# Latent attention: the scores of two heads in one interlude, the rotary parts as two strips of 64 rows, the values one tile later

### Which function is being tuned?

```python
q = jnp.einsum("bsr,rhd->bshd", rmsnorm(c_q, g_q_a), w_uq)        # 192 per head: 128 plain, 64 rotary
q = jnp.concatenate([q[..., :128], rope(q[..., 128:], positions)], axis=-1)
kv = jnp.einsum("bsr,rhd->bshd", rmsnorm(c_kv, g_kv_a), w_ukv)
k_nope, v = kv[..., :128], kv[..., 128:]
k_pe = rope(k_pe[:, :, None, :], positions)                        # one rotary key for all heads
k = concatenate([k_nope, broadcast(k_pe)], axis=-1)
s = einsum(q, k) * 192 ** -0.5 ; s = where(causal, s, -inf)
o = einsum(softmax(s), v)
```

### What does the change do?

- `scores` is called for even heads only and does two heads, h and h + 1: for each block of queries the two plain products, then the two rotary products, each with the 64 rows that are not zero (rows 0 to 63 for the first head, 64 to 127 for the second). The first head goes to bank 5, the second to bank 4. It comes at i = 0 and i = 6. `s_ready` goes up by two at its end.
- `values` comes at min(3k + 7, 15) instead of 3k + 6. In the order of the calls it stands before `probsT` of the next head.
- On DVE, the reciprocal (now `soft_sum`) stays in step min(3k + 7, 15), and the two products of `soft_out` go to min(3k + 8, 15).
- PE waits, before the transposes of the rotated queries into bank 4, for `s_max` of the whole group before.

```diff
-                st.link(V.scalar_tensor_tensor(sc[:], ps[:, 5, 0:384], ...
+                st.link(V.scalar_tensor_tensor(sc[:], ps[:, 5 - h % 2, 0:384], ...
...
-            def soft_out(h):
+            def soft_sum(h):
                 q = h % 2
                 dve.wait_ge(p_ready, 2 * h + 2)
                 if h:
                     dve.wait_ge(o_out, 2 * h)
-                st.link(V.reciprocal(stat[:, 148:150], stat[:, 34 + 4 * q:36 + 4 * q]))
+                st.step(V.reciprocal(stat[:, 148:150], stat[:, 34 + 4 * q:36 + 4 * q]))
+
+            def soft_out(h):
+                st.wait()
                 dve.wait_ge(o_ready, h + 1)
...
-                    if i == min(3 * k + 7, 15):
+                    if i == min(3 * k + 8, 15):
+                        if k == GROUP - 1:
+                            soft_sum(GROUP * r + k)
                         soft_out(GROUP * r + k)
+                    if i == 3 * k + 7:
+                        soft_sum(GROUP * r + k)
...
-                parts = ((qT[:, i], kT[:, i]), (qrT[:, i // 2], KP2[:, i % 2]))
                 for q, (c0, w) in enumerate(((0, P), (P, S))):
-                    for n, (a, b) in enumerate(parts):
-                        mm = PE_.matmul(ps[:, 5, c0:c0 + w], a[:, q * P:(q + 1) * P], b[:, 0:w],
-                                        start=n == 0, stop=n == 1)
-                mm.then_inc(s_ready, 1)
+                    qs = slice(q * P, (q + 1) * P)
+                    for k in range(2):
+                        PE_.matmul(ps[:, 5 - k, c0:c0 + w], qT[:, i + k, qs], kT[:, i + k, 0:w], start=True, stop=False)
+                    for k in range(2):
+                        rows = slice(ROPE * k, ROPE * k + ROPE)
+                        mm = PE_.matmul(ps[:, 5 - k, c0:c0 + w], qrT[rows, i // 2, qs], KP2[rows, k, 0:w],
+                                        start=False, stop=True)
+                mm.then_inc(s_ready, 2)
...
-                    if i == 3 * k:
+                    if k % 2 == 0 and i == 3 * k:
                         scores(GROUP * r + k)
                     if i == 3 * k + 4:
                         probsT(GROUP * r + k)
-                    if i == 3 * k + 6:
+                    if i == min(3 * k + 7, 15):
                         values(GROUP * r + k)
...
                             pe.wait_ge(m_tv, r)
+                            if r:
+                                pe.wait_ge(s_max, GROUP * r)
```

More of the change, by code:

```diff
@@ L1475, in soft_in @@
                     dve.wait_ge(p_ready, 2 * h)
-                st.link(V.scalar_tensor_tensor(sc[:], ps[:, 5, 0:384], float(NOPE + ROPE) ** -0.5, K("mask"),
+                st.link(V.scalar_tensor_tensor(sc[:], ps[:, 5 - h % 2, 0:384], float(NOPE + ROPE) ** -0.5, K("mask"),
                                                ALU.mult, ALU.add))
```

### Where does the old version spend its time?

One profiled execution on the slowest core, in us unless ns is written; L12 is line 12 of the kernel. 1 busy time (PEld: TensorE's weight loads), 2 busy tenths in 40 slices (PEclk: granted clock), 3 DMA queues, 4 the chain that ended last, 5 costly groups with the idle time before them and its releaser, 6 DMA issues.

```text
span 3590.2 us, 50766 instructions
## 1 busy us (share of the span) xinstructions
PE 3572.4 (100%) x17779; PEld 3010.2 (84%) x17779; DVE 2692.1 (75%) x3502; ACT 1783.8 (50%) x2146; POOL 147.9 (4%) x213
## 2 busy tenths in 40 slices
PE   9999999999999999999999999999999999999999
PEld 7898888888888888888888888878888888888887
DVE  5654567668997877777788887799986667667668
ACT  5554444544444444444444445557764555555544
POOL 4000000000000000000000000010000000000000
PEclk9999999999999999999999999999999999999999
DMA  7546658766667989898987786755556565666654
GB/s 256 170 159 201 192 179 279 270 199 222 206 223 301 356 296 336 296 336 296 336 299 281 278 278 220 183 181 172 168 172 217 171 204 183 194 191 186 193 188 146
DMA packets 211073, 826.99 MB, mean 230 GB/s; under 512 B 24017, under 2 KB 25297, under 8 KB 197089
## 3 DMA queue, kind: packets, MB, share of 16 engines
q1 hardware_dynamic: 177904, 640.23, 54.9%
q10 hardware_dynamic: 15264, 102.99, 7.6%
q0 software_dynamic: 17744, 81.59, 6.2%
HBM read 786.43 MB, written 38.29 MB: 230 GB/s over the span
## 4 chain that ended last, share of the span: by engine, by line
PE 94%; DVE 3%; DMA 1%; issue 1%; ACT 0%; POOL 0%; SPq 0%; ACTq 0%; DVEq 0%; POOLq 0%
PE ps L2495 24%; PE ps L2497 24%; PE ps L2496 24%; PE ps L3160 9%; PE ps L3164 5%; PE ps L2851 2%; PE ps L2590 1%; PE ps L2591 1%; PE ps L2592 1%; DVE lo L1374 1%; PE ps L2884 1%; PE ps L2605 1%; PE ps L2538 0%; DMA gate_scratch<-gst 0%; PE ps L3019 0%
## 5 line engine op out<-in xcount | busy, mean ns | idle before, releaser
L728 ACT CAST hi<-raw 128x1024 fp32r<-128x1024 f32 x1216 | 1272.7, 1048 | 1682.2 <-PE ps L2497 1465.3
L1374 DVE TENSOR_TENSOR lo<-raw,hi 128x1024 fp32r<-128x1024 f32 x1216 | 1476.4, 1218 | 830.5 <-ACT hi L728 826.7
L2495 PE MATMUL ps<-hi,xx 128*128 128x512 f32 x2176 | 862.7, 396 | 1.0 <-DVE lo L1374 0.9
L2497 PE MATMUL ps<-hi,xx 128*128 128x512 f32 x2176 | 848.5, 390 | 0.0
L2496 PE MATMUL ps<-lo,xx 128*128 128x512 f32 x2176 | 847.8, 390 | 0.0
L2495 PEld LDWEIGHTS ps<-hi,xx 128*128 128x128 f32 x2176 | 409.2, 188 | 88.8 <-issue 5.5
L2497 PEld LDWEIGHTS ps<-hi,xx 128*128 128x128 f32 x2176 | 408.7, 188 | 86.4
L2496 PEld LDWEIGHTS ps<-lo,xx 128*128 128x128 f32 x2176 | 409.3, 188 | 81.5
L2495 PE MATMUL ps<-hi,Ph 128*128 128x512 f32 x1020 | 401.2, 393 | 1.0 <-DVE X L1857 1.0
L2497 PE MATMUL ps<-hi,Pl 128*128 128x512 f32 x1020 | 397.5, 390 | 0.0
L2496 PE MATMUL ps<-lo,Ph 128*128 128x512 f32 x1020 | 397.0, 389 | 0.0
(11 more groups left out here) (485 smaller groups left out, 3888.7 us busy)
## 6 DMA issues: line engine op xcount, KB each, us to landing
raw<-in_peer_u SPq DMA_DIRECT2D x256, 512.0 KB, 4.8
raw<-in_peer_v SPq DMA_DIRECT2D x256, 512.0 KB, 4.6
mraw<-in_w_mod ACTq DMA_DIRECT2D x96, 1024.0 KB, 6.7
raw<-in_w_up SPq DMA_DIRECT2D x176, 512.0 KB, 3.5
raw<-in_w_in SPq DMA_DIRECT2D x143, 512.0 KB, 3.9
raw<-in_in SPq DMA_DIRECT2D x128, 512.0 KB, 3.5
raw<-in_w_down SPq DMA_DIRECT2D x88, 512.0 KB, 4.0
raw<-in_out SPq DMA_DIRECT2D x64, 512.0 KB, 4.0
```

What stands on the lines that cost most here:

```text
L728: SC.copy(hi[:, n0 % SPL, 0:w], raw[:, n0 % RAW, 0:w]).then_inc(hi_ready, 1)
L1374: V.tensor_tensor(lo[:, n0 % SPL, 0:w], raw[:, n0 % RAW, 0:w], hi[:, n0 % SPL, 0:w].bitcast(F32), ALU.subtract).then_inc(lo_ready, 1)
L2495: PE_.matmul(acc, xhi[:, k0 + k, xs], H, start=s0, stop=False)
L2497: mm = PE_.matmul(acc, xlo[:, k0 + k, xs], H, start=False, stop=s1)
```

### How long did it take before?

| | |
|---|---|
| median of 3 runs | 3591.28 us (3590.48 to 3592.86) |
| the profiled execution's own time | 3591.89 us |
| its span | 3590.2 us |
| granted clock of TensorE | 0.999 of full speed |
| PE busy | 3572.4 us, 100% of the span |
| DVE busy | 2692.1 us, 75% |
| ACT busy | 1783.8 us, 50% |
| DMA | 827 MB, 230 GB/s |

### What was predicted before the run?

PE bounds the kernel, busy for the whole span. Three groups with a rotation lose 5.2 us and the last 0.9: 3591.28 + 6.1 = 3597.4 us, range 3591.5 to 3600.5.

### What happened to the run time?

Change in run time: +0.14%.

The changed kernel takes 3596.64 us (median of 22 runs, 3595.5 to 3599.89), the kernel before, on the same chips, 3591.82 (22 runs, 3590.48 to 3593.55). The ratio is 1.0014, with a 95% interval of 1.0009 to 1.002: 4.8 us more, or 0.13%, less than the 0.2% of the prediction's bound. The forecast was +6.1 us, 3597.4. One run of all those reported here, one of the 11 with old steps for the values and four changes of shape, took 4858.49 us at a mean granted clock of 0.688, and its ratio leaves it out.

A forecast was written before the change was run, and what follows sets the result against it.

The forecast's parts named there:

- the prediction's bound: Whole kernel: a measurement can tell about 0.2%, 7.2 us, from no change; chance of the same 0.73.
- PE is the bound, and an interlude has no price of its own: PE busy 224.00 of 224 us; one head's scores cost 1.31 us, so joining two interludes alone gains nothing.
- Two strips at once: Paired scores on PE: rotary strips overlap, 0.22 and 0.43 us; a pair takes 2.76 us instead of 2.62.
- 0.20 us a change of shape: Paired scores on PE: four changes between full products and strips add 0.81 us a pair.
- The rival with free changes: Scores on PE: changes of shape cost nothing, pairs take 1.95 us, kernel 3590.9; chance 0.06.
- the one with strips one after another: Rival, scores on PE: strips don't overlap, a pair costs 3.41 us; +11.3, 3602.6; chance 0.07.
- the one in which the edit makes no strips: Rival, scores on PE: no change of shape, no overlap, pairs 2.62 us; +5.0, 3596.3; chance 0.03.
- The wait at tile 12 goes: PE's 0.14 us wait for DVE before the third head's values disappears.
- The wait at tile 15: PE waits about 1.5 us for DVE's products before the fourth head's values; 1.74 us a group, three groups 5.2.
- the rival in which it stays hidden: Tile 15: DVE reaches step 13 some 1.7 us earlier than worked out; +0.7, 3592.0; chance 0.12.
- The last group: Group without rotation: PE waits 0.60 us at tile 15, plus 2 x 0.14 for its pairs, 0.9 in all.
- The sum: Whole kernel: 5.2 + 0.9 = +6.1 us, 3597.4; the forecast has 0.72.

The follow-up runs named there:

- the first experiment: The changed kernel with the third head's two soft_out products back in DVE's step 13, ahead of its split; 3592.79 us against 3591.83 (ratio 1.0003).
- the second half: The kernel before with single scores kept, only values (PE) and soft_sum, soft_out (DVE) at the changed kernel's steps; 3593.93 us against 3591.43 (ratio 1.0007).

### Why was the prediction right, step by step?

- **PE is the bound, and an interlude has no price of its own.** Right. Joining interludes gained nothing: the paired interlude with full rows takes 2.62, twice 1.31.
- **Two strips at once.** Right: 2.76 us a pair, to the hundredth, and one strip costs what two cost. The rows with strips of 32 rows carried over to 64.
- **0.20 us a change of shape.** Right, measured as (2.76 - 2.36) / 2. The rival with free changes is out, and so are the one with strips one after another and the one in which the edit makes no strips (2.62 a pair). The Trainium skill's rule of a drain at a change of mode (TensorEngine Tiling (Array Packing), Key Properties) agrees with the gaps at 64 rows too; its rule that a pack lasts about one product (TensorE: Matmul & The Clock Gate, Part 3) agrees inside the pack, but has nothing for the 0.40 us at its two ends.
- **The wait at tile 12 goes.** Right (it was 0.14, 0.11 and 0.13 in the three groups). Not named in the prediction: three new waits of 0.15 at tile 10, for the first head's products, which had gone behind the split of step 8. The group's sum holds them, as it goes by the start of the fourth head's values.
- **The wait at tile 15.** Right in place and cause, 1.08 us where the prediction looked for about 1.5; the rival in which it stays hidden is out. In a group 1.74 was forecast and 1.34 found. The term that was mis-sized is the reciprocal: I gave it the 0.19 us it had before. In the changed kernel it is started with nothing waiting behind it (`step` in place of `link`), and the next instruction starts 0.07 later (155.92 to 155.99). It stands three times in the chain, ahead of the gate, ahead of the fourth head's soft_in and ahead of the two splits: 0.36 of the 0.4 us. The diff showed this edit; I had passed over it. Where the products follow it at once and wait for it, the same reciprocal has 0.19 again (157.49 to 157.68 in the first experiment). No run has the wait put back in the changed kernel, so the 0.36 rests on these rows.
- **The last group.** 0.60 for the wait, found 0.58; 0.9 in all, found 0.8.
- **The sum.** 6.1 us more forecast, 4.8 found: three times 0.4 and once 0.1 too much, all on one side. The range reached from 3591.5 to 3600.5 and would have held the time of the kernel before as well (3591.82), so the time alone tests little of the prediction; what bears it out are the length of the interludes and the places of the waits.
- **What the forecast did not see** is that the wait at tile 15 has a floor of 0.6 in every group. It changed no number of the changed kernel, since the chain through the rotation was later than the floor. It would have changed the answer to the question of what the second half does alone.

### What carries over to other kernels?

In this kernel strips paid by what they overlapped minus 0.40 us for each block of them between full products. So group everything of one shape before changing, and compare with multiplying zeros: here an interlude took 2.76 us with two blocks of strips, 2.62 with zeros, 2.36 with one block. Before moving a small product behind a larger one on an engine that is idle a quarter of the time, write down what that larger one waits for; if that is the busy engine's last tile, the small product inherits its lateness. And when an edit frees time on the bound, follow the chain past it: here pairing the scores moved a fixed block of work ahead of the gate, and PE arrived early at results that had become later.

### What did the runs show of the hardware that was not expected?

A wait cost PE more than the idle time in brackets: 0.84 in the row, 1.07 by starts, and 0.35 against 0.58, because the record before runs 0.16 us past the moment at which the next product could have started (157.77 + 0.39 against 158.00), and the waiting product's record begins 0.07 before the start that the next one's distance gives. By the same distances, PE's first product follows the end of DVE's releasing instructions by 0.22 us at each of these waits (158.85 to 159.07, 160.05 to 160.27). And the two strips of a pair start 0.007 us apart in the trace's single records; without the second one each of the two blocks of an interlude is 0.007 shorter, which is the 0.013 us found with one strip.
